# Five banks for the tiles of U, rows of a modulation sum moved among the scores and sums, and a gate row spread by rounded products

## What was changed

U's tiles go round over five banks (6, 7, 2, 3, 1) and not two. The two small products that turn the decay rows (`row_columns`, `row_maxima`) come one step of the output gate later. Of the 32 rows, 5 + 7 (before 5 + 10) stand ahead of the first pair of slots; 1, 3, 1 and 3 (before 2, 3, 0 and 4) behind the pairs 0, 1, 2 and 4; 5 (before 6) among the sums; and 7 (before 2) among the low parts of the output weights. The loads of three pieces of output weights come later among the rows' loads, and the last two gate pieces are loaded behind three pieces of the feed-forward weights. The first gate's sum is split into a high part (ScalarE) and a low part (VectorE), and spread by two rounded (fp32r) products with ones in each half in place of one float32 product.

```diff
@@ -81,13 +81,15 @@
 ROWS_STEPS = 16
 
 DVE_BOTH = (1, 3, 5)
-ROWS_AFTER = 4
+ROWS_AFTER = 5
 
 GATES_WITH = {2: (1,), 3: (2,), 4: (3,), 5: (4,), 6: (5,), 7: (6,)}
 Q_WITH = {3: (0, 1), 4: (2,), 5: (3,), 7: (4,)}
 
-ROWS_TURN, ROWS_FIRST = 5, 10
-ROWS_WITH = {0: 2, 1: 3, 4: 4}
+ROWS_TURN, ROWS_FIRST = 5, 7
+ROWS_WITH = {0: 1, 1: 3, 2: 1, 4: 3}
+ROWS_SUMS = {2: 1, 3: 1, 4: 1, 5: 1, 6: 1}
+ROWS_LOWS = (2, 2, 2, 1)
 
 AHEAD = 4
 SLOT_PAIRS = ((0, 1), (2, 3), (4, 5), (6, 7), (8,))
@@ -95,10 +97,11 @@
 FEW = 16 * (2 * NQUAD + 2)
 
 NROWS = NREST + KD
+LOADS_BEHIND = {17: WOUT, 20: WOUT + 1, 23: WOUT + 3}
 
 ROW_BANK = (5, 7)
 COL_BANK = 4
-U_BANK = (6, 7)
+U_BANK = (6, 7, 2, 3, 1)
 SUM_PAIR = (3, 1, 2, 0)
 ROWSUM_BANK = 1
 HEAD_BANK = (6, 7, 2, 3)
@@ -166,6 +169,8 @@
         nwb = at("nwb", [P, D], RW + 4096)
         acc = [at(f"acc_{i}", [P, D], RW + o) for i, o in enumerate((8192, 12288, 20480, 16384))]
         g1b = at("g1b", [P, D], RW + 20480)
+        g1H = at("g1H", [P, D], PR, F32R)
+        g1L = at("g1L", [P, D], RW + 20480, F32R)
         x_own = at("x_own", [P, D], RW + 4096)
         h2H = at("h2H", [P, KD, P], RW, F32R)
         junk2 = at("junk2", [P, D], RW + 4096)
@@ -238,7 +243,7 @@
         q_mm, q_ok, g_mm, o_mm, th_ok = (sem(n) for n in ("q_mm", "q_ok", "gates_mm", "o_mm", "th_ok"))
         g_act, rows_ok, row_mm, a_ok, thr_ok = (sem(n) for n in ("gates_act", "rows_ok", "row_mm", "decay_cols_ok", "thr_ok"))
         u_mm, u_act = sem("u_mm"), sem("u_act")
-        e_ok, e_mask, sum_H, sum_L = sem("e_ok"), sem("e_masked"), sem("sum_H"), sem("sum_L")
+        e_ok, e_mask, sum_H, sum_L, g1_parts = sem("e_ok"), sem("e_masked"), sem("sum_H"), sem("sum_L"), sem("g1_parts")
         s_mm, p_ok, ps_ok = sem("scores_mm"), sem("p_ok"), sem("p_sums_ok")
         ar_zero, ar_ok, md_mm, md_ok = sem("acc_zero"), sem("ada_rest_ok"), sem("mod2_mm"), sem("mod2_ok")
         ph_mm, rs_mm, rs_ok, f_t, f_ok = (sem(n) for n in ("ph_mm", "rowsum_mm", "rowsum_ok", "f_shift", "f_ok"))
@@ -388,14 +393,18 @@
                 load(i)
             for n in range(NREST):
                 rest(n)
-                if n in (RESTS + 1, RESTS + 3, RESTS + 7):
-                    load(WOUT + (n - RESTS) // 2)
+                if n in LOADS_BEHIND:
+                    load(LOADS_BEHIND[n])
             for i in range(WV, WV + 4):
                 load(i)
-            for j in range(4):
+            for j in range(2):
                 gate_piece(j)
             load(WOUT + 2)
-            for i in range(FF, NITEM):
+            for i in range(FF, FF + 3):
+                load(i)
+            for j in range(2, 4):
+                gate_piece(j)
+            for i in range(FF + 3, NITEM):
                 load(i)
             sp.wait_ge(e_out, 1)
             sp.dma_start(out[:, 0:HALF], x2[:, 0:HALF]).then_inc(out_done, 16)
@@ -519,7 +528,7 @@
                                      bias=1.0).then_inc(g_act, 1)
             for d in range(KD):
                 act.wait_ge(u_mm, d + 1)
-                nc.scalar.copy(U[:, d, :], B[U_BANK[d % 2]][:]).then_inc(u_act, 1)
+                nc.scalar.copy(U[:, d, :], B[U_BANK[d % len(U_BANK)]][:]).then_inc(u_act, 1)
             act.wait_ge(row_mm, 1)
             act.wait_ge(a_ok, 1)
             nc.scalar.activation(thr[:], B[7][:, 64 + NDC:64 + NDC + NH], ACT.Exp).then_inc(thr_ok, 1)
@@ -565,7 +574,11 @@
             act.wait_ge(rs_ok, 1)
             for d in range(KD):
                 shifted(d)
-            for i in range(4):
+            split_high(WOUT)
+            act.wait_ge(ar_ok, NREST)
+            act.wait_ge(*sums_done)
+            nc.scalar.copy(g1H[:], acc[2][:]).then_inc(g1_parts, 1)
+            for i in range(1, 4):
                 split_high(WOUT + i)
             nc.scalar.activation(sd[:, 11:12], eps[:, 0:1], ACT.Sqrt)
             act.wait_ge(gate_ok, 1)
@@ -859,13 +872,14 @@
                     dve.wait_ge(th_ok, 2)
                     dve.wait_ge(nw_in, 16)
                     nc.vector.scalar_tensor_tensor(th[:], th[:], 1.0, nwb[:], ALU.add, ALU.mult).then_inc(gate_ok, 1)
-                if d in (2, 4, 6):
-                    add_rests(2)
+                add_rests(ROWS_SUMS.get(d, 0))
                 f_sum(d)
             for i in range(4):
                 low(WOUT + i)
                 if i == 0:
-                    add_rests(2)
+                    dve.wait_ge(g1_parts, 1)
+                    nc.vector.tensor_tensor(g1L[:], acc[2][:], g1H[:].bitcast(F32), ALU.subtract).then_inc(g1_parts, 1)
+                add_rests(ROWS_LOWS[i])
             assert not rest_left
             dve.wait_ge(den_mm, 1)
             dve.wait_ge(thr_ok, 1)
@@ -1087,11 +1101,11 @@
 
             def u_tile(d):
                 wait_raw(pe, WK + d // 4)
-                if d >= 2:
-                    wait_u(pe, d - 2)
+                if d >= len(U_BANK):
+                    wait_u(pe, d - len(U_BANK))
                 w = raws[WK + d // 4][:].rearrange("p (h n) -> p h n", h=NH)
                 for h in range(NH):
-                    ins = nc.tensor.matmul(as_heads(B[U_BANK[d % 2]][:])[:, :, h, :], w[:, h, d % 4 * P:(d % 4 + 1) * P],
+                    ins = nc.tensor.matmul(as_heads(B[U_BANK[d % len(U_BANK)]][:])[:, :, h, :], w[:, h, d % 4 * P:(d % 4 + 1) * P],
                                            qT[:, h, :].rearrange("p (a b) -> p a b", a=2), start=True, stop=True,
                                            skip_group_check=True)
                 ins.then_inc(u_mm, 1)
@@ -1203,6 +1217,13 @@
                         ins = nc.tensor.transpose(B[DEN_BANK][:, 2 * i:2 * i + 2], rs[0:2, i * P:(i + 1) * P], ident[0:2, 0:2])
                     ins.then_inc(den_mm, 1)
 
+            def first_gate(j):
+                pe.wait_ge(g1_parts, 2)
+                for i, part in enumerate((g1H, g1L)):
+                    ins = nc.tensor.matmul(B[G1_BANK[j]][:], ones[:].bitcast(F32R), part[:, j * HALF:(j + 1) * HALF], start=i == 0,
+                                           stop=i == 1, skip_group_check=True)
+                ins.then_inc(g1_mm, 1)
+
             def gate_row(m, j, banks, done):
                 pe.wait_ge(ar_ok, (m + 1) * KD)
                 nc.tensor.matmul(B[banks[j]][:], ones[:], acc[m][:, j * HALF:(j + 1) * HALF], start=True,
@@ -1215,9 +1236,9 @@
                     ins = nc.tensor.transpose(B[HEAD_BANK[h]][:, k * P:(k + 1) * P], hg[:, h, k * P:(k + 1) * P], ident[:])
                 ins.then_inc(og_tr, 1)
 
-            gate_row(2, 0, G1_BANK, g1_mm)
+            first_gate(0)
             og_turn(0)
-            gate_row(2, 1, G1_BANK, g1_mm)
+            first_gate(1)
             og_turn(1)
             pe.wait_ge(rden_ok, 1)
             for i in range(NH):
```

## What the kernel has to compute

```python
c_act = silu(c)
mod = c_act @ ada_w + ada_b                    # 1024 -> 6 * 1024
sh1, sc1, g1, sh2, sc2, g2 = split(mod, 6)
h = rms_norm(x) * (1 + sc1) + sh1
x = x + g1 * mlstm_mixer(h, ...)               # q, k, v, output gate, input and forget gates
h = rms_norm(x) * (1 + sc2) + sh2
x = x + g2 * ((silu(h @ w_gate) * (h @ w_up)) @ w_down)
return rms_norm(x) * final_norm_w
```

## Where the time went without the edit

| | |
|---|---|
| time, median of 3 runs | 307.22 us (306.4 to 308.21) |
| the profiled execution's own time | 308.46 us |
| its span, slowest core (core 7) | 306.5 us (cores 301.2 to 306.5) |
| busy: TensorE, VectorE, ScalarE, GpSimd | 274.0, 217.8, 159.6, 17.6 us |
| mean granted TensorE clock, core 7 | 0.869 |
| read from HBM | 83.04 MB |

### Its profile

How to read it: one execution, slowest core, us unless ns; L and a number is a source line. 1 busy time by engine, 2 the same in 40 slices (tenths; PEclk the granted TensorE clock), 3 DMA queues, 4 the chain that set the end, 5 groups by cost and what they waited for, 6 DMA issues and landing times.

```text
span 306.5 us, 3723 instructions; the slowest of 8 cores (301.2 to 306.5 us)
## 1 busy us (share of the span) xinstructions
PE 274.0 (89%) x1350; PEld 218.2 (71%) x1350; DVE 217.8 (71%) x285; ACT 159.6 (52%) x232; POOL 17.6 (6%) x42
## 2 busy tenths in 40 slices
PE   0767788699999999699999999899999999999990
PEld 0644665594478888588888788688888888888880
DVE  0794111199793799989999658879877798778934
ACT  5794325640191553233047374885675557756723
POOL 8002000200230000001000000000000000000000
PEclk9999999978898888788888888998888888889897
DMA  6999999999999999957569999999999999900001
GB/s 174 313 325 340 329 340 342 337 337 328 318 340 288 326 317 356 336 212 222 223 187 276 309 354 326 323 335 343 318 338 341 343 333 327 314 0 0 3 0 68
DMA packets 15234, 83.83 MB, mean 274 GB/s; under 512 B 2380, under 2 KB 2540, under 8 KB 7408
## 3 DMA queue, kind: packets, MB, share of 16 engines
q1 hardware_dynamic: 13968, 81.68, 80.5%
q0 software_dynamic: 960, 1.63, 2.3%
q10 hardware_dynamic: 288, 0.27, 0.3%
HBM read 83.04 MB, written 0.52 MB: 273 GB/s over the span
## 4 chain that ended last, share of the span: by engine, by line
PE 55%; DMA 18%; DVE 12%; SPq 6%; issue 5%; ACT 2%; DVEq 0%
PE W L996 37%; DMA raw<-stream 10%; DMA rest<-ada_rest 8%; PE W L1159 6%; PE W L1188 6%; SPq L362 4%; PE W L1161 3%; DVE acc L711 2%; DVE xnL L823 2%; SPq L379 2%; PE W L1052 1%; DVE PT L811 1%; PE W L1268 1%; DVE mod L935 1%; DVE PLH L830 1%
## 5 line engine op out<-in xcount | busy, mean ns | idle before, releaser
L683 DVE TENSOR_TENSOR low<-raw,high 128x2048 fp32r<-128x2048 f32 x37 | 83.5, 2288 | 14.4 <-ACT high L477 14.4
L477 ACT CAST high<-raw 128x2048 fp32r<-128x2048 f32 x37 | 69.4, 1915 | 17.6 <-PE W L1161 15.1
L996 PE MATMUL W<-high,h2H 128*128 128x512 f32 x88 | 38.5, 437 | 0.8 <-DVE h2L L950 0.8
L996 PE MATMUL W<-low,h2H 128*128 128x512 f32 x88 | 37.5, 426 | 0.0
L996 PE MATMUL W<-high,h2L 128*128 128x512 f32 x88 | 37.4, 426 | 0.0
L1128 PE MATMUL W<-U,xT 128*128 128x256 f32 (+1 forms) x144 | 37.4, 431 | 0.0
L1128 PEld LDWEIGHTS W<-U,xT 128*128 128x128 f32 x144 | 31.6, 219 | 6.0 <-issue 0.5
L711 DVE SCALAR_TENSOR_TENSOR acc<-rest,cact,acc 128x1024 f32<-128x1024 f32 x22 | 28.1, 1278 | 8.5 <-DMA rest<-ada_rest 6.9
L1159 PE MATMUL W<-PLH,xnH 128*128 128x512 f32 x72 | 29.7, 449 | 2.5 <-DVE PLH L830 2.5
L1007 PE MATMUL W<-ident,xn 128*128 128x128 f32 x72 | 11.5, 316 | 12.8 <-DVE xn L738 12.8
L996 PEld LDWEIGHTS W<-high,h2H 128*128 128x128 f32 x88 | 18.7, 213 | 5.0 <-issue 1.6
(11 more groups left out here) (181 smaller groups left out, 424.3 us busy)
## 6 DMA issues: line engine op xcount, KB each, us to landing
raw<-stream SPq DMA_DIRECT2D x49, 1024.0 KB, 16.2
rest<-ada_rest SPq DMA_DIRECT2D x24, 512.0 KB, 23.1
ada<-ada_first SPq DMA_DIRECT2D x8, 1024.0 KB, 25.4
xn<-x SPq DMA_DIRECT2D x9, 512.0 KB, 10.9
gate<-ada_gates SPq DMA_DIRECT2D x4, 1024.0 KB, 5.1
nwb<-norm_w POOLq DMA_DIRECT2D x1, 512.0 KB, 11.4
x_own<-x POOLq DMA_DIRECT2D x2, 256.0 KB, 4.0
fwb<-final_w POOLq DMA_DIRECT2D x1, 512.0 KB, 11.2
```

Source lines behind the costliest of these rows:

```text
L477: nc.scalar.copy(highs[i][:], raws[i][:]).then_inc(w_H, 1)
L683: nc.vector.tensor_tensor(lows[i][:], raws[i][:], highs[i][:].bitcast(F32), ALU.subtract).then_inc(w_L, 1)
L996: ins = nc.tensor.matmul(out_ap, lhs[a], rhs[b], start=first and i == 0, stop=last and i == 2, skip_group_check=True)
```

## Timing with the edit

New time over old: 1.0173, so slower.

| | before | changed |
|---|---|---|
| time, median of 4 runs | 307.44 us | 312.31 us (311.68 to 313.29) |
| ratio, with its 95% interval | 1 | 1.0173 [1.0131, 1.0215] |
| profiled execution: own time | 308.46 us | 313.29 us |
| its span, slowest core | 306.5 us (core 7) | 311.4 us (core 5) |
| span of core 7 | 306.5 us | 309.5 us |

The kernel became 1.7% slower. Every ratio in this document, and its interval, compares undisturbed (fast) executions alone, while a time is the median of all runs, slow ones too. The hole in PE at the 22nd and 23rd slice (163 to 179 us) is new. VectorE (DVE) is itself idle in the first of the two and busy in the second, and the DMA engines are full.

A forecast was written before the change was run, and what follows sets the result against it. TensorE, nearly gapless before, was to wait for gated heads behind VectorE, itself held by its extra work and the late third gate piece. The terms: 307.2 + 6.9 - 1 = 313; predicted 313.0 us, range 305.0 to 316.0.

The forecast's parts named there:

- The wait of 2.62 us among U's tiles goes.: Between U's tiles, where two banks wait for ScalarE's copies: five banks take away TensorE's gap of 2.62 us.
- The wait of 2.51 us behind the scores goes, as 12 rows and not 15 stand ahead of the last pair of slots.: After the scores: TensorE's 2.51 us wait for VectorE's last low parts goes, as VectorE no longer starts late.
- The sums end 5.1 us sooner.: End of TensorE's sums: both gaps closed, so they end about 5.1 us sooner, near 150.5 instead of 155.6.
- VectorE has 7.8 us more between the sums and the heads, which alone spends the 5.1 us and brings the first head back to 174.: VectorE between sums and heads: seven rows and the gate's low part, 7.8 us more, return the first head to about 174.
- The gate pieces are released by the end of the sums.: Loads of the last gate pieces: they and the four loads ahead are all released by the end of the sums.
- The third gate piece lands 19 us behind the sums, and VectorE waits about 7.5 us for it.: Third gate piece behind four loads: 6.3 + 4 x 3.2 = 19 us after the sums, near 169.5; VectorE wants it at 162.
- The first head is turned at 181, 7 us late.: First turn of a head: 12 us of VectorE's work behind the third piece, so at 181 or so, 7 us late.
- The rounded products for the gate's row save about a microsecond that counts for nothing.: Products for the gate's row: about a microsecond of TensorE saved, in a stretch that waits for VectorE anyway.
- An idle TensorE may be granted a higher clock afterwards, 1 us.: After TensorE's idle stretch: a somewhat higher granted clock, for which one microsecond is taken off.
- the two terms: The sum for the whole kernel: 6.9 us added to 307.2, and 1 us taken off for the clock.

## Afterwards

### Why the prediction was right

**The main cause.** The change loads the last two gate pieces behind three 1 MB pieces of the feed-forward weights. VectorE reaches the third gate piece's first row at about 160 us, the piece is there at 167.4, and the heads, the output product and all that follows wait behind that row. This was tried on two chips where the kernel before took 300.9 us (A) and 301.1 us (B). With only those two loads put ahead of the feed-forward pieces the ratio to the kernel before was 0.9988 [0.9946, 1.0029] (A); the change as it is had 1.0171 [1.0129, 1.0212] (B), so 5.5 us hang on the loads' place, the whole loss. With two more pieces ahead of them it was 1.0394 (A), 12.2 us more than with none, for 12.7 us more of VectorE's wait. So each microsecond of that wait cost about one microsecond.

The prediction had this wait, its size and the path behind it right. Several of its steps were off, and the closeness of its number (313.0 against 312.31) is in part luck, as the points below show.

**Point by point**, on core 7 of the two traces, before and changed, that belong to the measured times (the first pair):

- *The wait of 2.62 us among U's tiles goes.* It did: 64 products in one run. *The wait of 2.51 us behind the scores goes, as 12 rows and not 15 stand ahead of the last pair of slots.* It did (0.3 us left), but the rows were misread: 12 and 15 stand ahead of the first pair, 17 and 20 ahead of the last. The difference of three is the same.
- *The sums end 5.1 us sooner.* They ended 8.8 us sooner (155.6 to 146.8), although U began 1.9 us later than in the trace before. Counted from the start of U the sums end 10.6 us sooner, and 9 to 12 us on each of the eight cores. This term was mis-sized: the granted clock, which I left as it was, was higher between 56 and 84 us (0.95 against 0.87) and above all between 126 and 146 us. The two kernels, before and changed:

```profile
126.00:146.00 20.00, 17.86 (x86) 15.27 (x87) 18.86 (x29) 6.19 (x11) 1.05 (x2) 0.83 0.74 242
```

```profile
126.00:146.00 20.00, 20.00 (x114) 17.11 (x113) 19.13 (x33) 5.61 (x9) 1.05 (x2) 1.00 0.63 206
```

  The columns are the stretch, its length, the busy time of TensorE, its weight loads, VectorE, ScalarE and GpSimd, then the granted clock, the DMA share and GB/s. 114 products against 86 went through in the same 20 us. None of this was kept, as the next stage waited for VectorE. Why the clock was higher there is not shown.
- *VectorE has 7.8 us more between the sums and the heads, which alone spends the 5.1 us and brings the first head back to 174.* The work was there as counted (five rows of 1.28 us and a low part of 1.2 us, 7.6 us). The 174 doesn't follow from the rows that it cites: 170.4 - 5.1 + 7.8, and 2.6 us of small steps behind, make 175.7. It is no term of the sum. With the late loads left out altogether TensorE still waited 9.9 us for the head, and the ratio was 0.9914 [0.9876, 0.9951]; with five rows left out as well the wait was 3.2 us and the ratio 0.9731. So the moved rows take back most of the gain ahead of them (2.6 us of 301 are left with the late loads out), and cost their full time or nearly so in their new place.
- *The gate pieces are released by the end of the sums.* They were not. The piece's buffer was free only when VectorE had summed the first piece, 8.2 us behind the sums (155.0 against 146.8), as the moved rows come later. With three pieces ahead this hardly showed, as the queue was busy until then. With none ahead it set the landing: asked for at 158.1 and there 5.1 us later, with up to 2.6 us of VectorE's waits left.
- *The third gate piece lands 19 us behind the sums, and VectorE waits about 7.5 us for it.* It was there 20.6 us behind them, and the wait was 7.65 us (6.2 to 8.0 on the eight cores). Each megabyte ahead costs about 3 us (3.2 predicted): on the chips of the higher clock the piece was there 21.5 us behind the sums with three feed-forward pieces ahead, and 27.6 us with five. The Trainium skill, "DMA: Bandwidth & Descriptors", section "Queues, rings and completion order", states that each DMA engine consumes the descriptors of a ring in ring order; the trace agrees: asked for when nothing was in flight ahead of it (no feed-forward piece ahead), the piece took 5.1 us, and behind four loads of its size 12.4 us.
- *The first head is turned at 181, 7 us late.* It was turned at 179.2, 5.2 us late. The sums ended 3.7 us sooner than forecast and the piece landed 1.6 us later behind them; from landing to head it took 11.8 us (12 predicted). So the difference to my 7 us is mostly the clock ahead of the heads.
- *The rounded products for the gate's row save about a microsecond that counts for nothing.* They stood at 163.4 to 164.2 us, in front of 15 us of waiting. With banks and products kept and all rows and loads back, the ratio was 1.0039 [1.0006, 1.0072].
- *An idle TensorE may be granted a higher clock afterwards, 1 us.* No run shows this term. From the first head to the end core 7 took 130.3 us, 132.4 before, with a granted clock of 0.91 between 250 and 290 us (before 0.84). Six of the eight cores were 1.6 to 2.4 us shorter there, but cores 2 and 3 were 0.5 us longer after the same wait. On the chips of the higher clock that part took 121.3 to 122.9 us whether TensorE had waited 3 or 24 us, with a granted clock of 0.96 to 1.00 between 200 and 290 us on every core, so that there was little to gain. What raised the clock in the first pair stays open.

In sum 307.2 + 6.9 - 1 = 313.1 (rounded to 313.0) was predicted and 312.31 measured. On core 7 the two terms came out at 5.2 and 2.1 us, so that its span grew by 3.1 us only, from 306.5 to 309.5, where 5.9 were predicted. The slowest core of the changed kernel's trace was core 5, which began U 3.1 us later than core 7 and turned its first head at 182.7; in the measured medians the kernel lost 4.9 us. That a late core brought the time near the forecast is luck. Why the start differed between cores was not looked into.

### What to carry to other kernels

When loads share one queue, look first at what frees the buffer of each load, as work that is moved on another engine can delay the request. Then count the megabytes that stand ahead of each load when it is asked for, and compare the landing with the moment its reader comes to it; one load behind three of its own size that nobody needs yet can hold the whole chain. When work is moved off one critical stretch, look at which engine ends the next one: here VectorE was relieved ahead of the scores and loaded just where TensorE would soon wait for it. A gap closed on the busiest engine is worth only what the next wait does not take back.

### What the runs showed of the hardware

- The granted clock of TensorE was 1.00 between 126 and 146 us on core 7, with 20.0 of 20 us busy, against 0.83 with 17.9 of 20 us busy before. It was 0.99 or 1.00 there on all eight cores (before 0.79 to 0.91). But between 100 and 120 us, with 20.0 of 20 us busy too, it was 0.81 on core 7, and it was back at 0.82 between 150 and 164 us. So busy time alone doesn't say which level is granted. The Trainium skill, "TensorE: Matmul & The Clock Gate", section "Seeing it yourself", states in its note on the current limiter that a die is held at 13/16 of 2.4 GHz while three or more of its cores run dense matmuls; the 0.81 of many stretches agrees, and the 1.00 (2.4 GHz) on all eight cores between 130 and 144 us differs, as do 90 us at 1.00 (200 to 290 us, 86 to 89 of them busy) on all eight cores of a variant with the gate pieces loaded first. No run here shows what decides between the two.
- Late in the wait of 15 us the clock stood at 0.50 (1.2 GHz; core 7, 170 to 176 us) and still did right behind it (179 to 181 us), and the turn of the first head took 0.69 us in place of 0.43.
- The kernel before took 307.4 us in the runs of the first pair, and 300.9 and 301.1 us on the two chips on which its variants were tried, with a mean granted clock of 0.86 to 0.90 and mostly 0.93 to 0.97. VectorE's durations were the same in all (a row 1.28 us). So at the higher clock the changed kernel's TensorE waits longer for VectorE: 18.3 us for the head in place of 15.0, of which 2.4 us are the shorter values (15.0 us in place of 17.4).
